# First layer's weights staged as f32 quarters and converted on the engines; one bias table rebuilt; two normalisations summed on TensorE

## The edit

- All 21 slots of the first layer are loaded as f32, in quarters of 128x1024 f32 (512 KB), converted in turn by VectorE and ScalarE. The first 20 quarters (the five mixer slots) go through eight staging buffers in the FFN's activation buffer; the quarters of the FFN go through three buffers, two of which are the third slot of the FFN's weight ring. For block 0 that ring (`WX`) has two slots, after that three again (`WF`). The stores to `wb` move to GpSimd's queue, and the 13 conversions by DMA fall away.
- The load of block 1 of x no longer waits for a matmul.
- The first bias table is stored as 2 x 512 x 8 (reversed positions), read into SBUF as rows of 1024, and its inner order is set by VectorE and ScalarE; the expanded table is stored from there to `eba` for the last layer.
- In the first normalisation and in the last one, the eight squares are bf16 and summed by eight matmuls with ones, in place of seven additions and a split into two bf16 parts.
- The scheduler's cost model gets other constants for some transfers.

Below, the hunks that carry this; the others hold the cost model's constants, the new DRAM table's declaration and the reversed input table.

```diff
@@ -655,20 +657,21 @@
             k = wkey if wkey in self.s.dram else ('w', n, half)
             self.s.dma('sp', key, [lambda e: e.dma_start(out=view, in_=src_b)], writes=[view], rk=[k])
         else:
-            if half is None and len(self.direct) < 8:
-                for h in range(2):
-                    st = self.stage[self.stn % 4]
-                    part = view[:, h * 2048:h * 2048 + 2048]
-                    src_h = src_f[:, h * 2048:h * 2048 + 2048]
-                    self.s.dma('sp', ('sg', self.stn % 4), [lambda e, st=st, src_h=src_h: e.dma_start(out=st, in_=src_h)], writes=[st])
+            if half is None and len(self.direct) < 21:
+                for h in range(4):
+                    q = self.stn % 8 if self.stn < 20 else 8 + self.stn % 3
+                    st = self.stage[q]
+                    part = view[:, h * 1024:h * 1024 + 1024]
+                    src_h = src_f[:, h * 1024:h * 1024 + 1024]
+                    self.s.dma('sp', ('sg', q), [lambda e, st=st, src_h=src_h: e.dma_start(out=st, in_=src_h)], writes=[st])
                     self.stn += 1
-                    if h == 0:
+                    if h % 2 == 0:
                         self.ts(part, st, 1.0, None, ALU.mult)
                     else:
                         self.act(part, st, AF.Copy)
             else:
                 self.s.dma('pool', ('wd',) + key, [lambda e: e.dma_start(out=view, in_=src_f)], writes=[view])
-            self.s.dma('sp', ('ws',) + key, [lambda e: e.dma_start(out=src_b, in_=view)], reads=[view],
+            self.s.dma('pool', ('ws',) + key, [lambda e: e.dma_start(out=src_b, in_=view)], reads=[view],
                        wk=[wkey if half is None else ('w', n, half)])
             self.direct.add(n)
 
@@ -772,7 +775,7 @@
         for j in range(n):
             o = slice(j * 4096 // n, (j + 1) * 4096 // n)
             self.s.dma('sp', ('x', int(xr.offset), j), [lambda e, o=o: e.dma_start(out=view[:, o], in_=src[:, o])], writes=[view[:, o]],
-                       rk=[] if first else [('xd', blk)], after=[self.s.lastpe] if first and blk == 1 and not self.dry else [])
+                       rk=[] if first else [('xd', blk)])
 
     def x_store(self, xr, blk, final):
         dst = self.y[blk] if final else self.xd[blk]
@@ -785,8 +788,15 @@
             return
         self.s.dma('pool', ('xs', int(xr.offset)), [lambda e: e.dma_start(out=dst, in_=view)], reads=[view], wk=[('y' if final else 'xd', blk)])
 
-    def norm(self, xr, gi, dst, bank, need=None, tmp=None):
-
+    def norm(self, xr, gi, dst, bank, need=None, tmp=None, idle=False):
+        if idle:
+            for c in range(8):
+                q = self.uv(144384 + 1024 * c, [512])
+                self.act(q, xr[:, c, :], AF.Square)
+                self.mm(bank, self.ones, q, c == 0, c == 7, sig=True)
+            for c in self.norm_out(xr, gi, dst, bank, self.RS, need):
+                yield c
+            return
         SQ, HL, rs = (self.SQ, self.HL, self.RS) if tmp is None else tmp
         for c in range(8):
             q = SQ[c % 3]
@@ -799,6 +809,10 @@
         self.tt(HL[1], rs, HL[0], ALU.subtract)
         yield 2
         self.mmg(bank, [(self.ones, h) for h in HL])
+        for c in self.norm_out(xr, gi, dst, bank, rs, need):
+            yield c
+
+    def norm_out(self, xr, gi, dst, bank, rs, need=None):
         self.act(rs, bank, AF.Ln, scale=1.0 / 1024, bias=RMS_EPS)
         self.act(rs, rs, AF.Exp, scale=-0.5)
         yield 6
@@ -823,29 +837,34 @@
                 self.act(rt, bank, AF.Relu)
                 self.tt(aT[:, fc, :], rt, rt, ALU.mult)
                 if m == 3:
-                    self.WF.done()
+                    self.FW.done()
                 if fc == 31:
                     self.c1done = True
                 yield 8
         for m in range(8):
-            w = self.WF.get(('w2', i, m))
+            w = self.FW.get(('w2', i, m))
             wv = w.rearrange("p (k n) -> p k n", k=32)
             bank = self.bank(m % 2)
             for kc in range(32):
                 self.mm(bank, wv[:, kc, :], aT[:, kc, :], kc == 0, kc == 31)
                 if kc % 8 == 7 and kc != 31:
                     yield 8
-            self.WF.done()
+            self.FW.done()
             self.tt(xr[:, m, :], xr[:, m, :], bank, ALU.add)
             if m == 7 and not last:
                 self.x_store(xr, blk, False)
             yield 8
 
+    def swap(self):
+        self.FW = self.WF
+        self.WF.open()
+        yield 0
+
     def c1_ok(self):
         return self.c1done
 
     def final(self, xr, blk, bank):
-        for c in self.norm(xr, 8, xr, bank):
+        for c in self.norm(xr, 8, xr, bank, idle=blk == self.nblk - 1):
             yield c
         self.x_store(xr, blk, True)
         yield 0
@@ -900,11 +919,24 @@
         self.tmn = 0
         eb = self.EB.rearrange("p a b c -> p (a b c)")
         if l == 0:
+            T0 = 103424
             for p in range(2):
-                self.s.dma('sp', ('eb', p), [self.table(0, p, 255 - (bt - 1) * 128, self.eba_t, (p * 3 + bt) * 1024, 6144) for bt in range(3)],
-                           rk=[('et', 0)], wk=[('eba', p)])
+                fns = []
+                for bt in range(3):
+                    src = bass.AP(self.eta_t, p * 4096 + (511 - 127 - 255 + (bt - 1) * 128) * 8, [[8, 128], [1, 1024]])
+                    v = self.uv(T0 + (p * 3 + bt) * 2048, [1024])
+                    fns.append(lambda e, src=src, v=v: e.dma_start(out=v, in_=src))
+                self.s.dma('sp', ('eb', p), fns, writes=[self.uv(T0 + p * 6144, [3072])], rk=[('et', 0)])
+                for bt in range(3):
+                    t = T0 + (p * 3 + bt) * 2048
+                    src = self.raw(t + 2 * 127 * 8, [[1, 8], [-8, 128]])
+                    dst = self.EB[:, p, bt, :].rearrange("q (h c) -> q h c", h=8)
+                    if bt % 2 == 0:
+                        self.ts(dst, src, 1.0, None, ALU.mult)
+                    else:
+                        self.act(dst, src, AF.Copy)
                 v = eb[:, p * 3072:p * 3072 + 3072]
-                self.s.dma('sp', ('ebl', p), [lambda e, v=v, p=p: e.dma_start(out=v, in_=self.eba[:, p * 3072:p * 3072 + 3072])], writes=[v], rk=[('eba', p)])
+                self.s.dma('pool', ('ebl', p), [lambda e, v=v, p=p: e.dma_start(out=self.eba[:, p * 3072:p * 3072 + 3072], in_=v)], reads=[v], wk=[('eba', p)])
             self.s.dma('sp', 'c2', [lambda e: e.dma_start(out=self.es, in_=self.sink_in[0, :].partition_broadcast(128))], writes=[self.es])
             self.act(self.es, self.es, AF.Exp)
         else:
@@ -914,7 +946,7 @@
     def a_kv(self, l, k, xr, bank):
 
         i = 3 * l
-        for c in self.norm(xr, i, self.hM, self.bank(bank[0])):
+        for c in self.norm(xr, i, self.hM, self.bank(bank[0]), idle=l == 0 and k == 0):
             yield c
         hM = self.hM
         w = self.WM.get(('akv', l))
@@ -1017,9 +1049,6 @@
                 self.x_load(self.xr(k), k, first)
             for c in self.a_kv(l, k, self.xr(k), (2, 3)):
                 yield c
-            if first and not self.dry:
-                for sid in [('w1', 0, j) for j in range(3, 8)] + [('w2', 0, j) for j in range(8)]:
-                    self.cast(self.idx[sid], [self.s.lastpe])
             for c in self.a_q(l, k, (2, 3)):
                 yield c
         if not last:
@@ -1368,10 +1397,12 @@
         self.hC = self.uv(self.HC_OFF, [8, 2048])
         self.WF = Stream(self, 'WF', [self.uv(self.WF_OFF + 8192 * j, [4096]) for j in range(3)])
         self.WM = Stream(self, 'WM', [self.uv(self.WM_OFF + 8192 * j, [4096]) for j in range(2)])
+        self.WX = Stream(self, 'WX', [self.uv(self.WF_OFF + 8192 * j, [4096]) for j in range(2)])
+        self.FW = self.WX
         self.pvn = 0
         self.wn = 0
         self.direct = set()
-        self.stage = [self.uv(self.AT + 8192 * j, [2048], F32) for j in range(4)]
+        self.stage = [self.uv(o, [1024], F32) for o in [self.AT + 4096 * j for j in range(8)] + [self.WF_OFF + 16384, self.WF_OFF + 20480, 212992]]
         self.stn = 0
         self.cast_on = False
         self.cast_every = 260.0
@@ -1388,11 +1419,18 @@
         if self.layers[0] % 3 == 0:
             self.x_load(self.XR[0], 0, True)
         s.dma('sp', 'c1', [lambda e: e.dma_start(out=pv, in_=self.prm_in)], writes=[pv])
-        for t in range(4):
+        b = self.bank(1)[:, 0:64]
+        for c in range(4):
+            self.mm(b[:, c * 16:c * 16 + 16], oh[:, c * 128:(c + 1) * 128], rb, True, True)
+        ea = et[:, 0, 0:64]
+        self.act(ea, b, AF.Exp)
+        ev = ea.rearrange("q (c p h) -> q c p h", c=4, p=2)
+        s.dma('pool', ('e', 0), [lambda e, p=p: e.dma_start(out=self.eta[p], in_=ev[:, :, p, :]) for p in range(2)], reads=[ea], wk=[('et', 0)])
+        for t in range(1, 4):
             b = self.bank(2 + t)[0:16, :]
             self.mm(b, rb, oh[:, t * 512:(t + 1) * 512], True, True)
```

(18 more changed lines are left out.)

## The program it belongs to

```python
def trunk(x, ...):                      # x: (B, 2048, 1024) f32; 24 sequences in all
    for i in range(4):                  # mixer kinds A, B, C, A
        h = rmsnorm(x, norm_mix_g[i])
        x = x + mixer[i % 3](h)         # A: banded attention, |key - query| <= 128,
                                        # bias from a T5 table, a sink logit per head
        x = x + squared_relu_mlp(rmsnorm(x, norm_ffn_g[i]), ffn_w1[i], ffn_w2[i])   # 1024 -> 4096 -> 1024
    return rmsnorm(x, final_g)

def rmsnorm(x, g):
    return x * rsqrt(mean(x * x, axis=-1) + 1e-6) * g
```

## Where the time went without the edit

| | before |
|---|---|
| median of 3 runs | 9358.33 us (lowest 9358.29, highest 10762.75) |
| profiled execution, time | 9352.61 us |
| profiled execution, span of its slowest core | 9351.1 us (cores 9317.6 to 9351.1) |
| TensorE busy with matmuls | 9048.6 us (97%), 44728 of them |
| idle time before matmuls, whole span | 288.3 us |
| VectorE, ScalarE, GpSimd busy | 53%, 38%, 3% |
| chain that ended last | PE 91%, DMA 4%, DVE 2%, ACT 1% |
| opening, 0 to 268 us: idle time before its 420 matmuls | 139.0 us (matmuls busy 114.8 us) |
| end: from the last FFN matmul (9332.7 us) to the end of the last normalisation's sum on TensorE | 9336.9 us |

### Its profile

One profiled execution on the slowest core, in us unless ns is written; L12 is line 12 of the kernel. 1 busy time (PEld: TensorE's weight loads), 2 busy tenths in 40 slices (PEclk: granted clock), 3 DMA queues, 4 the chain that ended last, 5 costly groups with the idle time before them and its releaser, 6 DMA issues.

```text
span 9351.1 us, 125907 instructions; the slowest of 8 cores (9317.6 to 9351.1 us)
## 1 busy us (share of the span) xinstructions
PE 9048.6 (97%) x44728; PEld 4068.1 (44%) x44728; DVE 4995.2 (53%) x7379; ACT 3547.8 (38%) x5414; POOL 243.8 (3%) x464
## 2 busy tenths in 40 slices
PE   4999999999999999999998999899989999999999
PEld 1344444444444444444443444344434444444444
DVE  3565655654454444454465437543753566666664
ACT  2443434432222222222474237423742444444442
POOL 1000000000000000000000000000000000000000
PEclk7999999999999999999999999999999999999999
DMA  9566666666666766665404530453045434444443
GB/s 186 176 175 187 179 180 189 169 193 189 181 188 189 192 200 185 184 186 176 148 35 167 197 124 34 179 189 120 34 176 190 172 144 167 159 156 171 149 162 131
DMA packets 255081, 1521.93 MB, mean 163 GB/s; under 512 B 43303, under 2 KB 43367, under 8 KB 101223
## 3 DMA queue, kind: packets, MB, share of 16 engines
q1 hardware_dynamic: 188680, 1294.36, 40.1%
q0 software_dynamic: 65792, 219.51, 11.7%
HBM read 1485.65 MB, written 219.22 MB: 182 GB/s over the span
## 4 chain that ended last, share of the span: by engine, by line
PE 91%; DMA 4%; DVE 2%; ACT 1%; issue 1%; SPq 0%; DVEq 0%; ACTq 0%; POOL 0%; POOLq 0%
PE PS L617 91%; DMA U<-wb 2%; DVE U L630 1%; ACT U L626 1%; DMA U<-wf 1%; DMA eba<-et 0%; DVE U L633 0%; DMA U<-x 0%; SPq L1401 0%; DVE U L639 0%; DMA et<-U 0%; DVE U L642 0%; DMA U<-oh 0%; DVEq L284 0%; ACTq L284 0%
## 5 line engine op out<-in xcount | busy, mean ns | idle before, releaser
L617 PE MATMUL PS<-U 128*128 128x512 bf16 (+3 forms) x44728 | 9048.6, 368 | 288.3 <-DVE U L639 110.5
L617 PEld LDWEIGHTS PS<-U 128*128 128x128 bf16 (+2 forms) x44728 | 4068.1, 99 | 5268.5 <-issue 897.9
L626 ACT ACTIVATE U<-PS 128x512 f32<-128x512 f32 (+7 forms) x3712 | 2548.7, 714 | 3500.7 <-PE PS L617 3269.7
L630 DVE TENSOR_TENSOR U<-U 128x512 bf16<-128x512 f32 (+3 forms) x3816 | 2563.6, 689 | 1988.5 <-ACT U L626 1893.4
L626 ACT ACTIVATE U<-U 128x512 f32<-128x512 f32 (+2 forms) x1677 | 1033.1, 628 | 2281.1 <-DVE U L630 2125.5
L630 DVE TENSOR_TENSOR U<-U,PS 128x512 f32<-128x512 f32 x768 | 525.9, 685 | 1242.3 <-PE PS L617 1237.4
L630 DVE TENSOR_TENSOR U<-PS,U 64x512 f32<-64x512 f32 (+1 forms) x960 | 762.2, 794 | 274.8 <-PE PS L617 164.5
L633 DVE SCALAR_TENSOR_TENSOR U<-U 128x512 bf16<-128x512 f32 (+1 forms) x864 | 588.1, 747 | 164.0 <-ACT U L626 161.8
L639 DVE TENSOR_SCALAR U<-PS 128x512 bf16<-128x512 f32 x288 | 198.6, 690 | 368.4 <-PE PS L617 366.0
L688 POOL DMA_DIRECT2D wb<-wf x356 | 187.3, 535 | 3384.0 <-PE PS L617 3174.7
L1108 DVE BATCH_NORM_STATS2 U<-U 128x6 f32<-128x512 f32 x192 | 133.2, 694 | 196.1 <-ACT U L626 196.1
(11 more groups left out here) (5 smaller groups left out, 0.9 us busy)
## 6 DMA issues: line engine op xcount, KB each, us to landing
U<-wb SPq DMA_DIRECT2D x1066, 1024.0 KB, 6.0
U<-xd SPq DMA_DIRECT2D x48, 2048.0 KB, 11.8
wb<-wf POOLq DMA_DIRECT2D x356, 256.0 KB, 12.0
xd<-U POOLq DMA_DIRECT2D x36, 2048.0 KB, 13.4
U<-x SPq DMA_DIRECT2D x11, 2048.0 KB, 12.4
y<-U POOLq DMA_DIRECT2D x11, 2048.0 KB, 7.2
U<-wf SPq DMA_DIRECT2D x16, 1024.0 KB, 26.2
od<-U POOLq DMA_DIRECT2D x24, 512.0 KB, 3.9
```

The costliest lines, as they stand in the source:

```text
L617: self.s.op('pe', lambda e: e.matmul(out, lhsT=l, rhs=r, start=start, stop=stop), reads=[l, r], writes=[out], signal=stop if sig is None e ...
L626: self.s.op('act', lambda e: e.activation(out=out, in_=in_, func=func, scale=scale, bias=bias), reads=[in_], writes=[out], tab='g' if func ...
L630: self.s.op('dve', lambda e: e.tensor_tensor(out=out, in0=a, in1=b, op=op), reads=[a, b], writes=[out])
```

## Expected

The prediction took arriving weights and tables, not TensorE, to bound the opening. It summed 138 us gained at block 0's FFN, less 35 of stalls and 5 for conversions, plus 2, to 100 us: 9258 us, range 9220 to 9315.

## On the chip

Run time went down by 0.64%.

| | before | after |
|---|---|---|
| runs, slowest core | 9358.29, 9358.33, 9356.89 us | 9287.26, 9307.92 us |
| ratio to before | | 0.9936, 95% interval 0.9907 to 0.9964 |
| profiled execution, span of its slowest core | 9351.1 us (core 6) | 9285.7 us (core 4) |
| the same, median of the 8 cores | 9334.7 us | 9264.5 us |
| TensorE busy with matmuls | 9048.6 us | 8996.9 us (867 matmul records are missing, by the count of weight loads) |

The kernel is 0.64% faster, about 60 us; the cores' median span in the profiled executions fell by 70.2 us.

What follows compares the result with a forecast made beforehand.

Steps and rivals of the forecast that it cites:

- The kernel is bound by weights and tables arriving: Opening, before 268 us: claimed limited by weight and table transfers, not by TensorE; 153 us pass without matmuls.
- FFN 0 starts near 125 to 135 us instead of 268: 138 us gained: Block 0's FFN start: 18 MB of f32 and 5 MB of stores at 201 GB/s take 114 us; 138 us gained.
- 26 us more went to the clock: Opening's 420 matmuls: took 114.8 us, would take 89 at the third stretch's pace; 26 us laid to the clock.
- the purse: Opening: all the time that could be won, about 179 us or 1.9%, from time without matmuls and the clock.
- 35 us of stalls: Block 0's FFN: a charge of 35 us, because its traffic in 202 us needs 272 GB/s.
- 5 us for conversions: 64 conversions on VectorE and ScalarE: a charge of 5 us for standing in the attention's way.
- The rate that was feared, 272 GB/s: Block 0's FFN: rate its loads, stores and other traffic need within 202 us; the opening moved 188 to 201.
- 2 us: Last normalisation, sums moved to TensorE: about 2 us given back, estimated from the 4 us its chain takes.
- Three quarter-size stages starve FFN 0: Block 0's FFN, way to a slower kernel: 20 us quarters, 79 GB/s, 400 us, time near 9420; slower by over 2%: 0.02.

## Review

### Why the prediction was right on the time, and where its sum was wrong

**The outcome and its main cause.** The time of the slowest core fell by 0.64% (ratio 0.9936, interval 0.9907 to 0.9964), about 60 us, and the cores' median span by 65 to 70 us; both measured times, 9287 and 9308 us, lie inside the range of 9220 to 9315 us, where 100 us less had been forecast. All of it arises before the first block is stored: that store left at 432.5 us before and at 362.3 us after, and from there to the end both kernels took 8901.5 us. The main cause is the new way in which the first layer's weights reach the core, above all that the 13 DRAM-to-DRAM conversions are out of the opening. With only the bias table put back to its old form, the changed kernel kept its whole gain (median span 9268.5 us, where the kernel before took 9339.2 and the change 9270.3). With 13 such conversions put back at their old place, beside the new table, the norm ahead of block 0's FFN came 34.2 us later and the whole gain was lost (9350.0 us against 9272.1 without them). That loss of 77.9 us overstates them, since this kernel moves the FFN's weights as f32 as well, 26 MB more up to the first store than the kernel before; the 34.2 us at the norm lie ahead of most of that.

**Why the two parts do not add.** The new table alone gave the kernel before 43.5 us, and nothing on top of the other part. The old table and the casts (these DRAM-to-DRAM conversions) hinder each other. At the norm ahead of block 0's FFN the old table cost 53.4 us in the kernel before and 99.2 us in the changed kernel with the casts put back, but -5.6 us without casts. The table goes in 256-byte pieces, 6144 of them, and its transfers alone held the DMA share (the mean busy share of the 16 DMA engines) at 0.50 and 89 GB/s; in the run of the 99.2 us its three issues of one half took 53.4 us of SyncE's queue among the casts, two stores of converted weights another 46.2 us, and all weight loads stood behind them. What those stores add in that run was not tried apart; in the changed kernel, put back on that queue alone, they cost nothing (9272.1 against 9270.3 us). In the kernel before (core 6), ahead of its casts, the table's stretch reads:

```profile
25.00:37.00 12.00, 10.50 (x48) 4.95 (x49) 6.83 (x11) 2.57 (x3) 0.00 (x0) 1.00 0.50 89
```

The Trainium skill, "DMA: Bandwidth & Descriptors", section "Why a DMA increments its semaphore by 16 and not by 1", says that a DMA runs on the largest number of engines up to 16 that divides the outermost dimension of both sides. The old table's is 8, so by that rule 8 of 16 engines carry it; the share of 0.50, in the kernel before and with the table put back, agrees. Its section "Specifications" sets 512 bytes as the least size for full rate; no run here tells that effect from that of the eight engines.

**"The kernel is bound by weights and tables arriving": right before the change, half right after.** The DMA share was 0.97 over the first 252 us. In the changed kernel it was 0.92 up to 110 us and 0.41 from 110 to 180 us, where TensorE was busy 56.1 of 70 us and its short waits ended with VectorE and ScalarE.

**"FFN 0 starts near 125 to 135 us instead of 268: 138 us gained": the step that failed.** The prediction took block 0's FFN to start at 268 us before and soon after its first weights are in. Both ends of it were wrong. Before, the FFN began at 243 us on the profiled core; 268.56 us was the end of a 14.8 us wait inside it, for a weight slot, and the stretch without gaps behind it was taken for the FFN's start. After, it began at 177.6 us and not at 125 to 135. That figure was 23 MB at 201 GB/s, the time at which the bytes are in. The bytes did come in, at 262 GB/s up to 110 us; but block 0's mixer had some 110 us of matmuls of its own to do, in a chain through VectorE and ScalarE, and its last 70 us did not wait for transfers. The norm ahead of that FFN began at 171.9 us against 252.7 (medians of the cores): the gain was 80.8 us, not 138.

**"26 us more went to the clock", counted into the purse: nearly nothing of it came back.** The granted clock stood at 0.73 over the opening before and at 0.79 and 0.87 in its two stretches after, between the levels of 1.2 and 2.4 GHz; the matmuls still came in bursts with waits between. 413 matmuls of the opening were busy 113.0 us before and 419 of them 113.1 us after.

**"35 us of stalls" and "5 us for conversions" in block 0's FFN: too dear, and the errors cancelled.** From the norm to the first store of x it took 190.4 us after and 179.8 before, 10.6 us more. With half of that FFN's f32 loads left out it took 170.2 us (and the whole kernel 16.2 us less), so the supply does cost 16 to 20 us; the kernel before had paid 14.8 us for a late slot in the same stretch, which the sum did not count. The rate that was feared, 272 GB/s, was reached: the changed kernel moved 273 GB/s from 180 to 365 us. The conversions cost nothing that shows: with all of them kept and half of the loads gone, TensorE was busy 159.3 of 160 us.

**"2 us" for the last normalisation: right.** From the last FFN matmul to the start of its first product it took 5.68 us before (9332.72 to 9338.40) and 3.54 us after (9269.50 to 9273.04). The last addition on VectorE and both steps that split the sum (L630, L639, L630 in the first fence) are gone from the chain's end. Before:

```profile
9334.33 0.70 DVE U L630
...
9335.13 0.44 DVE U L639
...
9335.66 0.70 DVE U L630
...
9338.40 0.75 DVE U L633
```

After:

```profile
9269.59 0.70 DVE U L632
...
9270.37 0.64 ACT U L628
...
9271.15 0.39 PE PS L619
...
9273.04 0.75 DVE U L635
```

**"Three quarter-size stages starve FFN 0", time near 9420 us: it did not come.** With three stages, quarters would have had to take 20 us to land; from 200 to 360 us their median was 7.5 us, and the longest wait for one in the chain of that FFN was 11.9 us. In the opening they did take 28.4 us, but there eight stages were in flight.

**The sum as it came out:** 80.8 less 10.6 at block 0 is 70.2 us, which is the difference of the median spans. The forecast's 138 - 35 - 5 + 2 had the sign right in its first two terms and the last; the conversions cost nothing that shows. The first was 57 us too large, and the stalls and conversions were 29 us too large together (40 against 10.6). The 2 us of the last normalisation do not show in the sum: the rest of the kernel took 8901.5 us in both, by medians over cores that lie up to 34 us apart, and around its first store the changed kernel has a new TensorE wait of 7.2 us for a slot read back from `wb`. That the forecast came no further off is in part luck: the forecast's 138 with the measured 10.6 would give 9229 us, and the measured 80.8 with the forecast's 40 would give 9315, the slow edge of the range.

**What stays open.** Four things were not tried by themselves: the load of block 1 of x freed of its wait (it left at 116.4 us before and at 53.0 us after), the quarters with eight stages against the halves with four, the first normalisation summed on TensorE, and the store of the new small table in 16-byte pieces. The new table cost some 6 us at the very beginning: the mixer's norm began to write its result at 26.3 us with it and at 20.2 us with the old one in the changed kernel, at 31.2 and 24.9 us in the kernel before. That covers the 5.6 us by which the changed kernel with the old table was ahead at the norm before block 0's FFN.

### What to carry to other kernels

Where transfers bound a stretch, look at what else is in the transfer engines then: work that is needed later, such as a conversion from DRAM to DRAM, costs the loads that are needed now, and two such burdens can cost more together than the sum of the two, so one taken away can hide what the other was worth. Once a stretch is freed of its transfers, its length is the chain of computation in it, not bytes over bandwidth; price both and take the longer. And before a gain is counted as "starts at A instead of B", check from a mark in the work itself, such as a norm or a store, that B is the start of it and not the end of a wait inside.

### What the runs showed of the hardware

- Small-piece transfers (256 bytes each piece, outermost dimension 8) held the DMA share at 0.50 and 89 GB/s, for 19 us with no other issue on SyncE's queue in the changed kernel with the old table, and for 12 us in the kernel before.
- While a 16 KB table was stored to DRAM in pieces of 16 bytes, all 8 cores of two kernels moved 30 to 96 GB/s at a DMA share of 0.58 to 1.01; the same kernels without that store moved 306 to 327 GB/s in the same 6 us. The store was not the only difference, and was not tried alone.
- Issuing on SyncE's queue is cheap only while the transfers keep up: the first issue of the table took 0.72 us, the longest 20.7 us without casts beside it and 41.5 us with them, and every load behind it in that queue waited.
- f32 loads, conversions on the engines and bf16 stores moved 273 GB/s at a DMA share of 0.87; the opening with DRAM-to-DRAM casts and the table in small pieces moved 191 at 0.97.
